# Attention of a hybrid trunk: scores ahead of the weight split on VectorE, norm means in other banks, four constant products out

### Which function is being tuned?

```python
q, k, v = jnp.split(h @ w_in, 3, axis=-1)
q = rms_norm(q.reshape(b, s, ATTN_HEADS, 2, d), q_gain)   # 8 heads, two halves of 64 each
k = rms_norm(k.reshape(b, s, ATTN_HEADS, 2, d), k_gain)
...
def probs(qb, kk):
    logits = jnp.einsum('bhqd,bhkd->bhqk', qb, kk) * scale + bias
    return jax.nn.softmax(jnp.where(visible, logits, -jnp.inf), axis=-1)
attn = probs(q1b, k1) - lam * probs(q2b, k2)
o = jnp.einsum('bhqk,bhkv->bhqv', attn, v)
o = rms_norm(o, subln_w) * (1.0 - lambda_init)
return o @ w_out
```

### What does the change do?

VectorE's part `scores` becomes a function of its own and is called ahead of the weight split of its quarter; before, it ran behind that split. In what stays in `attention`, a head's weights now come ahead of the scalings of raw q and k and of the q/k norm. The scaling of the third of the four q/k tiles moves from quarter 15 to quarter 16. The means of the q/k norm of the third and fourth tile go to banks 0, 1 and 2, 3, and the first two means of the output's norm to bank 0; before, all used bank 6 (the q/k norm also 7), where the transposes of the heads go. Four constant products leave TensorE's program.

```diff
-QK_SCALE_AT = {4 * t + 7: t for t in range(4)}
+QK_SCALE_AT = {7: 0, 11: 1, 16: 2, 19: 3}
+QK_MEAN_BANK = [6, 6, 0, 2]
...
+O_MEAN_BANK = [0, 0, 6, 6]
...
-                        B.finish(mm(bank[6 + hf][:, :], C("mean_hd"), sqb[:, hf, :], True, True), ("qk_ms", i))
+                        B.finish(mm(bank[B.at["qk_ms", i][0]][:, :], C("mean_hd"), sqb[:, hf, :], True, True), ("qk_ms", i))
...
                 if at in TURN_AT:
                     h = TURN_AT[at]
-                    if h == 0:
-                        B.claim(pe, ("v", 0))
-                        keep_busy(0, 1)
                     B.claim(pe, ("at", h))
-                    if h in (2, 3):
-                        keep_busy(6, 1)
                     pe.wait_ge(attn_ready, h + 1)
...
                     B.claim(pe, ("o_ms", b))
-                    if b == 0:
-                        keep_busy(6, 1)
                     pe.wait_ge(o_sq, b + 1)
-                    B.finish(mm(bank[6][:, :], C("mean_v"), qT[:, 2 * b:2 * b + 2, :], True, True), ("o_ms", b))
+                    B.finish(mm(bank[O_MEAN_BANK[b]][:, :], C("mean_v"), qT[:, 2 * b:2 * b + 2, :], True, True), ("o_ms", b))
...
-            def attention(at):
-                if at in RAW_SCALE_AT:
...
-                if at in QK_SCALE_AT:
...
+            def scores(at):
                 if at in SCORES_AT:
                     h = SCORES_AT[at]
...
                     ts_(s[:, 4:8], s[:, 0:4], -1.0, None, ALU.mult).then_inc(logit_ready, 1)
+
+            def attention(at):
                 if at in WEIGHTS_AT:
                     h = WEIGHTS_AT[at]
...
+                if at in RAW_SCALE_AT:
...
+                if at in QK_SCALE_AT:
...
+                scores(4 * n)
                 split(n, 2)
                 attention(4 * n)
...
+                scores(4 * n + 1)
                 split(n, 3)
...
                 attention(4 * n + 1)
+                scores(4 * n + 2)
                 split(n + 1, 0)
...
                 attention(4 * n + 2)
+                scores(4 * n + 3)
                 split(n + 1, 1)
                 attention(4 * n + 3)
```

More of the change, by code:

```diff
@@ L358, in hybrid_trunk @@
                 for hf in range(2):
-                    B.plan(("qk_ms", 2 * QK_MEAN_AT[at] + hf), 6 + hf)
+                    B.plan(("qk_ms", 2 * QK_MEAN_AT[at] + hf), QK_MEAN_BANK[QK_MEAN_AT[at]] + hf)
             if at in SCORES_AT:
@@ L367, in hybrid_trunk @@
             if at in O_MEAN_AT:
-                B.plan(("o_ms", O_MEAN_AT[at]), 6)
+                B.plan(("o_ms", O_MEAN_AT[at]), O_MEAN_BANK[O_MEAN_AT[at]])
             if at % 4 == 0 and at < 24:
@@ L1218, in attention @@
                             act.wait_ge(qk_done, i - 1)
-                        B.release(fn(rq[:, hf, :], bank[6 + hf][:, :], ACT.Ln, bias=C("eps")), ("qk_ms", i))
+                        B.release(fn(rq[:, hf, :], bank[B.at["qk_ms", i][0]][:, :], ACT.Ln, bias=C("eps")), ("qk_ms", i))
                         B.released(act, ("qk_ms", i))
@@ L1242, in attention @@
                     B.ready(act, ("o_ms", b))
-                    B.release(fn(qT[:, 2 * b:2 * b + 2, :], bank[6][:, :], ACT.Ln, bias=C("eps")), ("o_ms", b))
+                    B.release(fn(qT[:, 2 * b:2 * b + 2, :], bank[O_MEAN_BANK[b]][:, :], ACT.Ln, bias=C("eps")), ("o_ms", b))
                     B.released(act, ("o_ms", b))
@@ L1667, in attention @@
                     last.then_inc(attn_ready, 1)
+                if at in RAW_SCALE_AT:
+                    t = RAW_SCALE_AT[at]
+                    dve.wait_ge(rstd_ready, 1)
+                    for hf in range(2):
+                        i, h = 2 * t + hf, 4 * (t // 2) + 2 * hf
+                        B.ready(dve, ("qk", i))
+                        B.release(per_token((kT if t % 2 else qT)[:, h:h + 2, :], two(bank[2 * (t % 2) + hf][:, :])),
+                                  ("qk", i))
+                if at in QK_SCALE_AT:
+                    t = QK_SCALE_AT[at]
+                    dest, gain = (kT, colB[:, K_GAIN:K_GAIN + 1]) if t % 2 else (qT, small[:, 25:26])
+                    for hf in range(2):
+                        i, h = 2 * t + hf, 4 * (t // 2) + 2 * hf
+                        dve.wait_ge(qk_rstd, i + 1)
+                        stt(out=dest[:, h:h + 2, :], in0=dest[:, h:h + 2, :], scalar=gain, in1=two(rq[:, hf, :]),
+                            op0=ALU.mult, op1=ALU.mult).then_inc(qk_done, 1)
                 if at in O_SCALE_AT:
```

### What did one profiled run look like?

One profiled execution on the slowest core, in us unless ns is written; L12 is line 12 of the kernel. 1 busy time (PEld: TensorE's weight loads), 2 busy tenths in 40 slices (PEclk: granted clock), 3 DMA queues, 4 the chain that ended last, 5 costly groups with the idle time before them and its releaser, 6 DMA issues.

```text
span 1623.5 us, 24872 instructions
## 1 busy us (share of the span) xinstructions
PE 1582.6 (97%) x9163; PEld 1257.7 (77%) x9163; DVE 1298.7 (80%) x1568; ACT 1101.8 (68%) x1305; POOL 92.8 (6%) x69
## 2 busy tenths in 40 slices
PE   7999999999999999999999999999999999999997
PEld 7768999999998989676776776776776776776775
DVE  5666655556788764998999998998998999999996
ACT  5566544444665464777877877878778778788785
POOL 0001100010003300200000000000000000000000
PEclk9999999999999999999999999999999999999999
DMA  9324554544442248999999999999999999999980
GB/s 331 109 104 130 187 194 169 190 174 156 155 157 105 104 150 305 336 377 376 375 379 366 375 383 360 376 378 360 378 380 354 383 380 354 384 380 351 385 327 11
DMA packets 188259, 455.72 MB, mean 281 GB/s; under 512 B 4088, under 2 KB 4586, under 8 KB 188186
## 3 DMA queue, kind: packets, MB, share of 16 engines
q1 hardware_dynamic: 184938, 443.82, 74.7%
q0 software_dynamic: 2928, 10.17, 2.5%
q10 hardware_dynamic: 320, 0.73, 0.1%
HBM read 449.45 MB, written 5.26 MB: 280 GB/s over the span
## 4 chain that ended last, share of the span: by engine, by line
issue 56%; PE 32%; DVE 6%; ACT 3%; POOL 2%; DMA 0%; POOLq 0%; ACTq 0%; DVEq 0%
PE bank L694 31%; DVE split_mem L1600 1%; DVE split_mem L2079 1%; DVE mem L1741 1%; ACT split_mem L1183 1%; ACT mem L1233 1%; POOL out L660 1%; POOL mem L668 1%; DVE mem L1643 1%; POOL mem L632 0%; DMA rows<-norm_mix 0%; DVE mem L1775 0%; DVE mem L1787 0%; PE bank L1000 0%; DVE mem L1752 0%
## 5 line engine op out<-in xcount | busy, mean ns | idle before, releaser
L694 PE MATMUL bank<-split_mem 128*128 128x256 f32 (+1 forms) x8064 | 1461.9, 342 | 14.4 <-DVE split_mem L1600 4.6
L694 PEld LDWEIGHTS bank<-split_mem 128*128 128x128 f32 (+1 forms) x8064 | 1142.3, 178 | 301.3 <-issue 10.4
L2079 DVE TENSOR_TENSOR split_mem<-mem,split_mem 128x1024 fp32r<-128x1024 f32 x668 | 811.8, 1229 | 80.0 <-ACT split_mem L1493 74.6
L1493 ACT CAST split_mem<-mem 128x1024 fp32r<-128x1024 f32 x672 | 705.8, 1052 | 203.7 <-PE bank L694 203.0
L1600 DVE TENSOR_TENSOR split_mem<-mem,split_mem 128x1024 fp32r<-128x1024 f32 x172 | 215.0, 1261 | 162.0 <-ACT split_mem L1183 161.8
L1183 ACT CAST split_mem<-mem 128x1024 fp32r<-128x1024 f32 x172 | 177.9, 1044 | 170.9 <-PE bank L694 167.3
L694 PE MATMUL bank<-mem 128*64 128x128 f32 (+7 forms) x376 | 40.6, 300 | 2.3 <-POOL mem L632 1.8
L660 POOL DMA_INDIRECT out<-mem,flag x8 | 11.6, 1451 | 533.5 <-ACT mem L1480 533.5
L1509 ACT ACTIVATE mem<-bank,small 96x512 f32<-96x512 f32 x56 | 38.4, 685 | 3.8 <-DVE small L2024 3.8
L2086 DVE TENSOR_TENSOR mem<-mem,bank 96x512 f32<-96x512 f32 x56 | 37.9, 677 | 0.0
L694 PEld LDWEIGHTS bank<-mem 128*64 128x64 f32 (+2 forms) x376 | 32.1, 164 | 7.5 <-issue 5.0
(11 more groups left out here) (195 smaller groups left out, 535.8 us busy)
## 6 DMA issues: line engine op xcount, KB each, us to landing
mem<-moe_w_gate SPq DMA_DIRECT2D x56, 2048.0 KB, 9.2
mem<-moe_w_up SPq DMA_DIRECT2D x56, 2048.0 KB, 9.1
mem<-moe_w_down SPq DMA_DIRECT2D x56, 2048.0 KB, 9.4
mem<-ssd_w_in SPq DMA_DIRECT2D x10, 2048.0 KB, 8.0
mem<-ffn_w_gate SPq DMA_DIRECT2D x7, 2048.0 KB, 7.8
mem<-ffn_w_up SPq DMA_DIRECT2D x7, 2048.0 KB, 7.9
mem<-ffn_w_down SPq DMA_DIRECT2D x7, 2048.0 KB, 7.8
mem<-attn_w_in SPq DMA_DIRECT2D x5, 2048.0 KB, 12.4
```

Of the source, the lines that this page charges most:

```text
L694: return nc.tensor.matmul(o, lhsT, rhs, start=start, stop=stop, skip_group_check=shared)
L1493: nc.scalar.copy(wsplit[:, EXPERT_BUFFER[n % SPLITS], 0, :].rearrange("p (k n) -> p k n", n=w.shape[2]), quarter(w, q)).then_inc(w_hi, 1)
L2079: tt_(lo, quarter(w, q), hi.bitcast(F32), ALU.subtract).then_inc(w_lo, 1)
```

### What were the times without the change?

| what | value |
|---|---|
| median of 3 runs | 1625.12 us (1624.79 to 1627.18) |
| the profiled execution's own time | 1625.37 us |
| its span | 1623.5 us |
| TensorE busy | 1582.6 us (97%) |
| VectorE busy | 1298.7 us (80%) |
| ScalarE busy | 1101.8 us (68%) |
| granted TensorE clock, mean | 0.993 |

### Faster or slower?

Faster: a run takes 0.6% less time than it did.

The changed kernel takes 1616.54 us, median of 5 runs (1615.62 to 1617.81), against 1625.47 us (1624.79 to 1627.18) for the kernel before, run beside it: 8.9 us less, ratio 0.994 with a 95% interval of 0.993 to 0.9951. The profiled execution took 1616.62 us, with a span of 1614.6 us, TensorE 98% busy and a mean granted clock of 0.996.

A forecast was written before the change was run, and what follows sets the result against it. TensorE was held to set the pace, with holes, from about 66 to 130 us. Terms 3.2 + 0.72 + 1.19 + 1.41 = 6.5 us, less 1.2, leave 5.3 us: 1619.8 us, range 1616.8 to 1623.8 us.

The forecast's parts named there:

- The scores ahead of the split add nothing of their own, and 1.2 us are given back at the split of the normed output: Scores up to 2 us sooner per head only let the sum be reached; TensorE's 1.35 us normed-output wait grows, costing 1.2 us.
- Three of four constant products count in full, 3.2 us: TensorE, about 66 to 130 us: of 4.3 us in constant products, 3.2 us count; the fourth only filled a VectorE wait.
- Separate banks remove waits of 0.72 and 1.19 us: Sharing bank 6: transposes' 0.72 us wait for the norm's logarithm and output mean's 1.19 us wait for transposed weights' copy go.
- The scaling of 1.41 us no longer stands ahead of head 2's weights: TensorE's 2.19 us wait for a head's weights shrinks by about the 1.41 us of q/k scaling ahead of it.
- The strongest way to the other side: a lower clock without the constant products: TensorE idles longer; clock falls in three or four more stretches, 2 to 3 us each: about 1629 us; slower: chance 0.08.
- The gain reaches the end: Later stages follow without a fixed start, so a gain at about 66 to 130 us reaches the end nearly whole.

### Why the prediction had the direction right, and the main cause and the size wrong

The main cause of the 8.9 us is that VectorE takes a head's scores ahead of the slot's weight split. That alone, in the kernel before, gave 6.0 us (1620.24 against 1626.21 us, ratio 0.9964); taken back alone from the changed kernel it cost 7.0 us (1623.54 us, against 1616.54 us measured apart; 6.4 us by the kernel before beside it). The four constant products, which the prediction held to be the largest term, gave nothing that can be measured when they alone went (ratio 0.9998, 0.9989 to 1.0007). A quarter, below, is the step of a quarter of a weight tile by which the engines advance; the first heads' scores fall in quarter 12.

- **The scores ahead of the split add nothing of their own, and 1.2 us are given back at the split of the normed output.** This step failed, and it is the largest error. VectorE works in order: at quarter 23 of the changed kernel with the scores put back behind the split, it stood idle for 2.84 us behind a split that still wanted its rounded input, while the scores were ready 3.57 us before they were taken. Exponentials, weights and the normed output all come after the scores, so TensorE's waits for weights and output move with them. Taken ahead, the scores let ScalarE's wait for the scores' maxima fall from 18.9 to 8.6 us, and little was given back at the normed output: its wait went from 1.35 to 1.62 us, and the stretch from quarter 23 to 25 even became 0.12 us shorter (10.95 to 10.83 us). The profile had shown the cause as ScalarE's wait for the maxima, its largest idle time with one releaser; the prediction saw that wait and priced it at nothing.
- **Three of four constant products count in full, 3.2 us.** Putting all four back into the changed kernel cost 2.4 us, so the term was too large, though of the right order once the waits around it were short. By themselves they mostly filled waits: the first one's 1.12 us turned into waiting, and the transposes behind it started at the same moment.
- **Separate banks remove waits of 0.72 and 1.19 us.** Both waits went, but the banks were credited with what the order removes too. With the old banks put back the changed kernel took 1615.79 us, no slower than with the new ones. The first wait was for ScalarE's logarithm, and that starts 2.05 us sooner in the changed kernel, counted from quarter 12's first product (8.64 against 10.69 us), because the exponentials ahead of it do; with the old banks it stayed at nothing. The second was 0.57 us with the old banks, and the waits just behind took it up. At the first wait the new banks are enough as well: with the scores put back behind the split and the new banks kept, the transposes did not wait. What the new banks would give as the only change to the kernel before was not run.
- **The scaling of 1.41 us no longer stands ahead of head 2's weights.** Right in kind and too small: scalings put back ahead of the weights cost 2.9 us. At quarter 16 they cost 1.32 us; at quarter 17 they cost another 0.96 us, since the scaling of the raw keys (1.28 us) stood ahead of head 3's weights in the same way, and this was not counted.
- **The strongest way to the other side: a lower clock without the constant products.** It did not come in the changed kernel's trace. The granted clock between 80 and 90 us rose from 0.83 to 1.00, and the twelve products of quarter 16 took 3.00 instead of 4.35 us. These 1.35 us are not a gain by themselves: with the constant products out alone, the twelve took 3.01 us as well, TensorE then waited 1.98 us for head 3's weights, and quarter 17's products started only 0.19 us sooner (27.74 against 27.93 us after quarter 12's first). In that same kernel the lower clock did come elsewhere: the products of quarters 14 and 23 took 4.61 and 4.28 us, where about 3.1 and 3.3 us were usual, with a granted clock of 0.83 from 70 to 80 and from 110 to 120 us. So the risk was real, at 1.0 to 1.5 us a stretch instead of the 2 to 3 us that the prediction gave it. Why the changed kernel was spared is not shown.
- **The gain reaches the end.** Right. From quarter 12 to 25 8.73 us are gained, less the 0.70 us by which this execution reached quarter 12 later; the dense layer's weight loads are issued 8.0 us sooner from 122 to 334 us, the experts' first load 9.3 us sooner (582.73 against 592.02 us), and the span ends 8.9 us sooner. Between 380 and 430 us, where nothing was changed, the granted clock was 1.00 instead of 0.97; the parts of the change have no instruction there, so about 1 us of the 8.9 came in code that the change does not touch, and whether the change brought it is open.

So the direction was right, but for the most part not for the reasons counted: the forecast gain of 5.3 us credited the banks with what the order also did, and left out the order itself and its effect behind quarter 21. The losses of the parts taken back one by one, 7.0 + 2.9 + 2.4 + 0 = 12.3 us, are more than 8.9: the parts overlap, as one wait ends with the later of two causes. What stays open: undoing the scores' order cost 7.0 us in the median and 6.1 us in the stretch from quarter 12 to 25 of its trace (66.02 - 59.89), doing it alone gave 6.0 us and 4.9 us there (68.62 - 63.70). Executions of one kernel differ by up to 3.4 us (1624.68 to 1628.12 us in 15 runs of the kernel before), each trace is of one execution, that of the scores put back being among its fastest (1621.43 us of 1621.35 to 1624.58), and which executions have how many slow stretches was not followed further.

### What carries over to other kernels?

On an engine that works in order, ask of each wait what stands behind it and is already ready: a short step that begins a chain over other engines belongs ahead of a long one that waits and has slack. It has a price to look at: in the changed kernel VectorE itself waits 8.1 us for scores between 20 and 140 us, though between 20 and 170 us no wait of TensorE for the attention's weight splits behind them shows. Read a large idle time with a single releaser on a helper engine, even where the pacing engine's own waits look short. Taking out a filler ahead of a wait gave nothing here until the wait behind it was short; separate banks gave nothing once the engine that released the shared one came sooner.

### What did the runs show of the hardware?

The same products ran slowly in one kernel and at full rate in another after much the same wait. After waits of 0.53 and 1.6 us the 24 products of quarter 24 took 3.13 us in the changed kernel (waits 0.53 and 1.62) and 4.59 us with the constant products back (0.53 and 1.61), with a granted clock of 0.63 in that stretch (116.94 to 121.40 us) against 1.00 in the changed kernel. After a wait of 2.19 us the products of quarter 16 took 4.35 us in the kernel before, and after 2.13 us 3.01 us with the scores behind the split. A wait's length alone did not tell here whether the clock would fall.

The 24 products of quarter 24 in the kernel with the constant products back:

```profile
116.94 4.59 PE L696 MATMUL bank<-split_mem 128*128 128x256 f32 x24 [1.61 <-DVE split_mem L1681]
```
